# Reordering VectorE's work within slots, spreading its long runs, and inverting grouped softmax sums on VectorE in an 8-core encoder block

### What is the reference?

```python
h = rms_norm(x, norm_mix)                      # x (2, 8192, 1024) f32
aq, ak, av, bq, bk, bv, ga, gb = split_cols(h @ w_in)
# grouped attention: 8 query heads, 2 key/value heads, head size 64
aq = apply_rope(rms_norm(aq, q_norm_a), ang_axial); ak = apply_rope(rms_norm(ak, k_norm_a), ang_axial)
oa = softmax(aq @ ak.T / 8) @ av
# differential attention: 4 heads, two maps each, value size 128
ob = (softmax(bq1 @ bk1.T / 8) - lam * softmax(bq2 @ bk2.T / 8)) @ bv
ob = rms_norm(ob, subln_b) * (1.0 - lambda_init)
y = sigmoid(ga) * (oa @ w_proj_a) + sigmoid(gb) * (ob @ w_proj_b)
x = x + y @ w_out
h = rms_norm(x, norm_ffn)
x = x + (silu(h @ w_gate_ffn) * (h @ w_up_ffn)) @ w_down_ffn     # D_FF 2816
return rms_norm(x, norm_final)
```

### What does the change do?

1. In each slot VectorE's list is sorted: first what reads job banks, then the end of a chunk (EV), then the rest (LATE).
2. At the end of a chunk of kind A VectorE copies the two sums as well, inverts them in four pieces of 128 columns in four slots, and multiplies in a fifth. ScalarE's logarithm and exponential are gone, and with them its semaphores.
3. The eight products of XN, eight in one slot before, take a slot each; the query rope is cut into QB and QR. The products of the norms (H, OUT) start four slots later during attention, some of them in every second slot.
4. Gates run quarter by quarter within each half of the 16 feature blocks, start 6 slots earlier, and their inputs are loaded 16 slots apart. Several distances between jobs are changed, and the products of quarter 3 are laid differently between the down products of quarter 2.

```diff
 def gate_items():
-    return [Item("G", (qc, fb), 8, 0) for fb in range(16) for qc in range(4)]
+    return [Item("G", (qc, 8 * half + fb), 8, 0) for half in range(2) for qc in range(4) for fb in range(8)]
...
-    for o in range(4):
-        out += [down[o]] + mix[4 * o:4 * o + 4]
-    return out + out_items(3) + down[4:] + up_items(3) + down_items(3)
+    for o in range(3):
+        out += [down[o]] + mix[6 * o:6 * o + 6]
+    return out + out_items(3) + down[3:] + up_items(3) + down_items(3)
...
     if k == "QA":
-        return xn_slot(plan, key[0]) + 10 if key[1] == 0 else after("QB", (key[0], key[1] - 1), 1)
+        return xn_slot(plan, key[0]) + 12 if key[1] == 0 else after("QB", (key[0], key[1] - 1), 1)
     if k == "G":
-        return W1 + 16
+        return W1 + 10
     if k == "WO" and key == (1, 0):
-        return after("NL", (0,), 32)
+        return after("NL", (0,), 48)
...
     if k == "GT" and key[1] == 0:
-        return after("NF", (key[0],), 17)
+        return after("NF", (key[0],), 19)
...
-                if it is not None and it.last is not None and s == it.last + 6:
+                if it is not None and it.last is not None and s == it.last + (4 if s > FULL + 8 else 6):
                     specials.append(Item(norm, (qc,), 1, s))
...
         if s % 64 == 2:
-            plan.whole[s] = jobs = take(room if in_b else min(room, 4), s, False, False, two)
+            plan.whole[s] = jobs = take(room, s, False, False, two)
...
+def norm_slot(kind, qc, e, c):
+    if e + 12 >= FULL:
+        return e + 8 + c
+    return e + 12 + (c if kind == "NF" and qc < 2 else 2 * c)
+
+LATE = ("XN", "QR", "D0", "D1", "D2", "D3", "OB", "H", "OUT", "SS", "RV", "AF")
...
-        dve[xn_slot(plan, i)].append(("XN", i))
+        for c in range(8):
+            dve[xn_slot(plan, i) + c].append(("XN", (i, c)))
...
-        sp[W1].append(("XG", i))
+        sp[W1 + 16 * i].append(("XG", i))
...
+    for c in range(NCH):
+        dve[64 * c + 66].append(("EV", c))
+        if CHUNKS[c][0] == "A":
+            for i in range(4):
+                dve[64 * c + 68 + i].append(("RV", (c, i)))
+            dve[64 * c + 72].append(("AF", c))
+    for row in dve:
+        row.sort(key=lambda x: 1 if x[0] == "EV" else 2 if x[0] in LATE else 0)
...
 def values_half(g, f, p, n, m, half, start, stop):
     p.wait_ge(f.v_o, c)
-    p.wait_ge(f.a_o, a_before(c))
...
 def att_scalar(g, f, a, s0, s1):
-            if s % 64 == 2:
-                a.wait_ge(f.p_pv, 64 * (c + 1))
-                a.wait_ge(f.v_fin, c)
-                a.e.activation(out=f.lt1[0:64, :], in_=g.PS[2][64:128, 0:512], func=AF.Ln)
-                a.e.activation(out=f.lt1[64:128, :], in_=g.PS[2][0:64, 512:1024], func=AF.Ln).then_inc(f.a_o, 1)
-            elif s % 64 == 3:
-                a.wait_ge(f.a_o, a_before(c) + 1)
-                a.e.activation(out=f.lt1[:], in_=f.lt1[:], func=AF.Exp, scale=-1.0).then_inc(f.a_r, 1)
...
 def att_vector(g, f, v, s0, s1):
                     v.e.tensor_copy(f.o1[0:64, :], g.PS[2][0:64, 0:512])
-                    v.e.tensor_copy(f.o1[64:128, :], g.PS[2][64:128, 512:1024]).then_inc(f.v_o, 1)
+                    v.e.tensor_copy(f.o1[64:128, :], g.PS[2][64:128, 512:1024])
+                    v.e.tensor_copy(f.lt1[0:64, :], g.PS[2][64:128, 0:512])
+                    v.e.tensor_copy(f.lt1[64:128, :], g.PS[2][0:64, 512:1024]).then_inc(f.v_o, 1)
...
+            if what == "RV":
+                c, i = it
+                v.wait_ge(f.v_o, c + 1)
+                v.e.reciprocal(f.lt1[:, 128 * i:128 * i + 128], f.lt1[:, 128 * i:128 * i + 128]).then_inc(f.v_r, 1)
+                continue
+            if what == "AF":
+                kind, j, qc = CHUNKS[it]
+                v.wait_ge(f.v_r, 4 * a_before(it) + 4)
                 v.e.tensor_tensor(out=f.oaT[qc][:, j, :], in0=f.o1[:], in1=f.lt1[:], op=ALU.mult).then_inc(f.v_fin, 1)
```

More of the change, by code:

```diff
@@ L630, in make_plan @@
             specials.append(it)
-        for c in [c for c in BCH if ("L2", c) in plan.at and plan.at[("L2", c)].last is not None and plan.at[("L2", c)].last + 18 == s]:
+        for c in [c for c in BCH if ("L2", c) in plan.at and plan.at[("L2", c)].last is not None and plan.at[("L2", c)].last + 22 == s]:
             specials.append(Item("MS", c, 1, s))
@@ L652, in make_plan @@
             continue
-        if not queue and later and not cur and s > ((plan.at[("G", (3, 15))].last or s) + 8 if len(later) < 2 else W1):
+        if not queue and later and not cur and s > ((plan.at[("G", (3, 15))].last or s) + 12 if len(later) < 2 else W1):
             queue = later.pop(0)
@@ L701, in build_slots @@
             dve[e + 1].append(("QB", it))
+            dve[e + 3].append(("QR", it))
             dve[e + 5].append(("QP", it))
@@ L731, in build_slots @@
             for c in range(8):
-                dve[e + 8 + c].append(("H", (it.key[0], c)))
+                dve[norm_slot(kind, it.key[0], e, c)].append(("H", (it.key[0], c)))
         elif kind == "NL":
@@ L736, in build_slots @@
             for c in range(8):
-                dve[e + 8 + c].append(("OUT", (it.key[0], c)))
-                sp[e + 9 + c].append(("OUT", (it.key[0], c)))
+                x = norm_slot(kind, it.key[0], e, c)
+                dve[x].append(("OUT", (it.key[0], c)))
+                sp[x + 1].append(("OUT", (it.key[0], c)))
         elif kind == "GT":
@@ L758, in build_slots @@
         if b in QAT:
-            last = max(tm, xn_slot(plan, QAT[b]))
+            last = max(tm, xn_slot(plan, QAT[b]) + 8)
             assert r + 4 <= xn_slot(plan, QAT[b])
@@ L778, in build_slots @@
     for qc in range(4):
-        sp[done("G", (3, 15)) + 4 if qc == 0 else XR2 if qc == 2 else done("NL", (0 if qc == 1 else 1,)) + 18].append(("XR", qc))
+        sp[done("G", (3, 15)) + 4 if qc == 0 else XR2 if qc == 2 else done("NL", (0 if qc == 1 else 1,)) + 32].append(("XR", qc))
         for o in range(8):
@@ L1134, in att_scalar @@
             a.e.activation(out=f.P[n % RP][:], in_=g.PS[n % 2][:], func=AF.Exp, scale=0.125).then_inc(f.a_p, 1)
-        c = s // 64 - 1
-        if 0 <= c < NCH and CHUNKS[c][0] == "A":
-            if s % 64 == 2:
-                a.wait_ge(f.p_pv, 64 * (c + 1))
-                a.wait_ge(f.v_fin, c)
-                a.e.activation(out=f.lt1[0:64, :], in_=g.PS[2][64:128, 0:512], func=AF.Ln)
-                a.e.activation(out=f.lt1[64:128, :], in_=g.PS[2][0:64, 512:1024], func=AF.Ln).then_inc(f.a_o, 1)
-            elif s % 64 == 3:
-                a.wait_ge(f.a_o, a_before(c) + 1)
-                a.e.activation(out=f.lt1[:], in_=f.lt1[:], func=AF.Exp, scale=-1.0).then_inc(f.a_r, 1)
         for what, it in ACT_AT[s]:
@@ L1186, in att_vector @@
     for s in range(s0, s1):
[L1187 to L1190, removed]
+        for what, it in DVE_AT[s]:
+            if what == "EV":
+                c = it
                 v.wait_ge(f.p_pv, 64 * (c + 1))
@@ L1193, in att_vector @@
                 v.wait_ge(f.v_fin, c)
-                if kind == "A":
+                if CHUNKS[c][0] == "A":
                     v.e.tensor_copy(f.o1[0:64, :], g.PS[2][0:64, 0:512])
-                    v.e.tensor_copy(f.o1[64:128, :], g.PS[2][64:128, 512:1024]).then_inc(f.v_o, 1)
+                    v.e.tensor_copy(f.o1[64:128, :], g.PS[2][64:128, 512:1024])
+                    v.e.tensor_copy(f.lt1[0:64, :], g.PS[2][64:128, 0:512])
+                    v.e.tensor_copy(f.lt1[64:128, :], g.PS[2][0:64, 512:1024]).then_inc(f.v_o, 1)
                 else:
@@ L1199, in att_vector @@
                     v.e.tensor_copy(f.o2[:], g.PS[2][:, 512:1024]).then_inc(f.v_o, 1)
-            elif s % 64 == 4 and kind == "A":
-                v.wait_ge(f.a_r, a_before(c) + 1)
+                continue
+            if what == "RV":
+                c, i = it
                 v.wait_ge(f.v_o, c + 1)
+                v.e.reciprocal(f.lt1[:, 128 * i:128 * i + 128], f.lt1[:, 128 * i:128 * i + 128]).then_inc(f.v_r, 1)
+                continue
+            if what == "AF":
+                kind, j, qc = CHUNKS[it]
+                v.wait_ge(f.v_r, 4 * a_before(it) + 4)
                 v.e.tensor_tensor(out=f.oaT[qc][:, j, :], in0=f.o1[:], in1=f.lt1[:], op=ALU.mult).then_inc(f.v_fin, 1)
-        for what, it in DVE_AT[s]:
+                continue
             if what in ("H", "OUT"):
@@ L1224, in att_vector @@
                 k = g.k
-                i = it
+                i, c = it
                 b = KORD.index(OWN[i])
@@ L1230, in att_vector @@
                 v.wait_ge(k.d_n, 16 * (i - 1))
-                for c in range(8):
-                    ins = v.e.scalar_tensor_tensor(out=k.xn[:, c, :], in0=k.xf[:, c * 512:(c + 1) * 512], scalar=g.gains[:, c:c + 1], in1=k.rr[:], op0=ALU.mult, op1=ALU.mult)
-                ins.then_inc(k.v_xn, 1)
+                ins = v.e.scalar_tensor_tensor(out=k.xn[:, c, :], in0=k.xf[:, c * 512:(c + 1) * 512], scalar=g.gains[:, c:c + 1], in1=k.rr[:], op0=ALU.mult, op1=ALU.mult)
```

(7 more changed lines are left out.)

### What does the profiler show before the change?

The page is one execution under the profiler, slowest core; times in us unless marked ns, Lnnn a source line. Parts: engine busy times, 40 slices in busy tenths (PEclk is TensorE's granted clock), DMA queues, the critical chain, the costliest instruction groups (busy, mean ns, idle before and its releaser), DMA issues.

```text
span 3064.9 us, 65621 instructions; the slowest of 8 cores (3029.7 to 3064.9 us)
## 1 busy us (share of the span) xinstructions
PE 2797.4 (91%) x23319; PEld 1300.0 (42%) x23376; DVE 1139.7 (37%) x1691; ACT 2291.8 (75%) x2612; POOL 400.2 (13%) x371
## 2 busy tenths in 40 slices
PE   4898988899999989999988999998999989999887
PEld 3674434444444433444333444433444433434433
DVE  5883445333333312222234333233311133334543
ACT  2567988899999988888777888877999978771111
POOL 2351122124434200000000000000000000000000
PEclk8778999999999999999999999999999999999998
DMA  6673344265454433333433333345111234345553
GB/s 174 190 236 108 87 107 91 70 154 140 116 135 118 103 128 91 97 107 103 128 109 92 108 116 115 107 121 154 42 53 49 87 114 107 112 141 142 158 148 121
DMA packets 162328, 358.60 MB, mean 117 GB/s; under 512 B 21728, under 2 KB 56864, under 8 KB 152736
## 3 DMA queue, kind: packets, MB, share of 16 engines
q1 hardware_dynamic: 152880, 308.66, 32.6%
q0 software_dynamic: 9136, 45.74, 8.2%
HBM read 343.16 MB, written 68.30 MB: 134 GB/s over the span
## 4 chain that ended last, share of the span: by engine, by line
PE 79%; DVE 6%; DMA 6%; issue 5%; ACT 3%; SPq 1%; POOL 0%; DVEq 0%; ACTq 0%; POOLq 0%
PE ps L1067 35%; PE ps L983 9%; PE ps L1048 8%; PE ps L967 7%; PE ps L966 7%; PE ps L982 4%; PE ps L998 4%; ACT P L1134 2%; PE ps L190 1%; DMA xf<-x_T 1%; PE ps L197 1%; DMA rrn<-r_scr 1%; DMA lt<-m_scr 1%; DVE x2T L1214 1%; DMA r_scr<-rp 1%
## 5 line engine op out<-in xcount | busy, mean ns | idle before, releaser
L1134 ACT ACTIVATE P<-ps 128x1024 bf16<-128x1024 f32 x2048 | 2021.8, 1028 | 340.8 <-PE ps L966 222.9
L983 PE MATMUL ps<-P,VA 64*128 64x512 bf16 x4096 | 967.0, 384 | 3.3 <-DVE o L1196 3.3
L982 PE MATMUL ps<-P,vb 64*128 64x512 bf16 x4096 | 963.4, 382 | 1.0 <-DVE o L1199 1.0
L1067 PE MATMUL ps<-yT,W 64*128 64x512 bf16 x1840 | 471.6, 377 | 3.4 <-DVE acc L1303 3.3
L967 PE MATMUL ps<-qc,KA 64*128 64x512 bf16 x2048 | 416.0, 384 | 52.9 <-ACT P L1134 42.2
L966 PE MATMUL ps<-qc,kb 64*128 64x512 bf16 x2048 | 426.9, 381 | 14.7 <-ACT P L1134 12.8
L983 PEld LDWEIGHTS ps<-P,VA 64*128 64x128 bf16 x4096 | 340.3, 95 | 112.0 <-issue 20.0
L1303 DVE TENSOR_TENSOR acc<-acc,ps 128x512 f32<-128x512 f32 x240 | 165.0, 687 | 555.8 <-PE ps L998 555.7
L982 PEld LDWEIGHTS ps<-P,vb 64*128 64x128 bf16 x4096 | 321.9, 95 | 96.2 <-issue 35.0
L1067 PE MATMUL ps<-aT,W 64*128 64x512 bf16 x1148 | 299.6, 380 | 8.2 <-DMA W<-w_scr 8.0
L1067 PE MATMUL ps<-xb,Wkb 64*128 64x512 bf16 x992 | 258.0, 381 | 11.4 <-DVE kt L1277 11.2
(11 more groups left out here) (198 smaller groups left out, 2714.9 us busy)
## 6 DMA issues: line engine op xcount, KB each, us to landing
W<-w_scr SPq DMA_DIRECT2D x352, 256.0 KB, 3.0
kb<-k_scr SPq DMA_DIRECT2D x128, 256.0 KB, 3.0
vb<-v_scr SPq DMA_DIRECT2D x128, 256.0 KB, 3.7
kxf<-x_T SPq DMA_DIRECT2D x14, 2048.0 KB, 13.5
w_scr<-w_all POOLq DMA_DIRECT2D x100, 256.0 KB, 5.0
xf<-x_T SPq DMA_DIRECT2D x16, 1024.0 KB, 10.2
oaT<-x_T SPq DMA_DIRECT2D x16, 1024.0 KB, 10.6
ktb<-tab_b SPq DMA_DIRECT2D x16, 512.0 KB, 4.5
```

The source lines that it names most:

```text
L982: return p.e.matmul(out, lhsT=f.vb[i % 4][r, (kt % 8) * 128:(kt % 8 + 1) * 128], rhs=rhs, start=start, stop=stop)
L983: return p.e.matmul(out, lhsT=g.VA[r, kt, 64 * m:64 * m + 128], rhs=rhs, start=start, stop=stop)
L1067: ins = p.e.matmul(bank_ap(g, it.bank), lhsT=lhsT, rhs=rhs, start=start, stop=last)
L1134: a.e.activation(out=f.P[n % RP][:], in_=g.PS[n % 2][:], func=AF.Exp, scale=0.125).then_inc(f.a_p, 1)
```

### How long did it take before?

| what | value |
|---|---|
| median of 3 runs | 3084.69 us (3071.8 to 3481.12) |
| profiled execution | 3066.03 us, span 3064.9 us (core 4) |
| spans of the cores | 3029.7 to 3064.9 us, granted clock 0.955 to 0.961 |
| PE busy | 2797.4 us (91%) |
| ACT busy | 2291.8 us (75%), of it exponentials (L1134) 2021.8 us, 2048 of 1028 ns |
| DVE busy | 1139.7 us (37%) |
| POOL busy | 400.2 us (13%) |
| chain that ended last | PE 79%, DVE 6%, DMA 6%, issue 5%, ACT 3% |

### Did it help?

Change in run time: -3.5%.

| | before | after |
|---|---|---|
| runs, us | 3071.8, 3084.69, 3187.77, 3481.12 | 2966.3, 2973.17, 3261.43, 3382.07 |
| ratio of undisturbed runs | 1 | 0.9647, 95% interval 0.9548 to 0.9747 |
| profiled execution, us | 3066.03 | 2973.17 |
| spans of the cores, us | 3029.7 to 3064.9 | 2945.4 to 2971.8 |
| granted clock of the cores | 0.955 to 0.961 | 0.968 to 0.975 |

Two of the four runs of either kernel were disturbed, with one die or both at a lower clock; the medians over all runs (3136.23 and 3117.3 us) mix both kinds and can't be compared, so the ratio is the result: 3.5% faster, some 93 us between the two profiled executions.

What follows compares the result with a forecast made beforehand. The prediction took TensorE to bound the kernel nearly everywhere, with only its idle time to win. From 3084.7 us it took 25 (exponentials) and 20 (job banks), added 8 (PS[2] later), and gave about 3048 us, range 3005 to 3088.

Steps and rivals of the forecast that it cites:

- within 2%: Whole kernel: the measured time stays within 2% of the time before, chance 0.71.
- That TensorE bounds and only its idle time can be won: Whole kernel: TensorE, busy 2797.4 of 3064.9 us, bounds nearly everywhere; no matmuls are removed, so only idle time is winnable.
- ScalarE's three instructions: Grouped chunk ends: dropping two logarithms and one exp, 1807 ns at each of 16, recovers about 25 of 42.2 us.
- PS[2] free later: Grouped chunk ends: four VectorE copies free PS[2] 1.05 us later, 17 us over 16 ends; half charged, 8 us.
- Order within the slot and shorter bursts: VectorE's slots: reading job banks first and cutting bursts recovers 11.2 us and similar shorter waits, some 20 us together.
- Gate order and distances: Plan of jobs: new gate order and changed distances move jobs in time but not their number; put at zero.
- The way to the other side: Grouped ends: 128-column reciprocals take 3.3 us, holding job banks 9 us each, about 3200 us; slower by over 2%: 0.07.

### Why was the prediction right about the direction and wrong about the size?

The prediction was 1.2% faster (3048 of 3084.7 us). The measured ratio is 0.9647, 3.5%; the two runs of the changed kernel behind it took 2966.3 and 2973.17 us, below the range of 3005 to 3088, and "within 2%", given 0.71, was missed.

**The main cause.** TensorE stops less, and each longer stop had also cost it its clock. Within attention its gaps fell from 145.6 to 85.6 us and its stretches at 1.2 GHz from 17 to 5.5 a core (92.2 to 25.6 us; the difference is worth some 33 us, as the same matmuls take twice as long there); attention got 86 us shorter with the same matmuls. Three parts of the change share this. With the old plan of jobs put back alone, attention grew by 53 us (some 10 us less in that kernel's other runs); with the inversion back on ScalarE alone, by 23.5 us; with VectorE's old order in each slot alone, by 23 us.

**That TensorE bounds and only its idle time can be won: right in kind, incomplete.** The prediction took idle time as the only prize, and of that it named 53 us of waits (42.2 for exponentials, 11.2 for VectorE's reading of banks) where TensorE's gaps in attention came to 146. In the kernel before, a stop of 4.4 us at a chunk's end was followed by 5 us at granted clock 0.51, 26 matmuls where 47 fit at full clock. Two more copies of 0.69 us at each of 16 ends, 22 us of extra stop, made attention 41 us longer and brought the half-clock stretches around those ends from 3.5 to 14 a core. So the sum lacked a whole term, some 33 us in this change. (The Trainium skill, "TensorE: Matmul & The Clock Gate", section "HAM oscillation — how this bites in real kernels", describes waits between bursts of matmuls that make the next burst start at the lower clock; this trace agrees, with 0.51 behind the 4.4 us stop.)

**ScalarE's three instructions, 1.8 us at all 16 grouped ends, 25 us recovered: the size came out by luck, the reason was another.** With the inversion put back on ScalarE attention lost 23.5 us, but 22.4 of them in the five chunks (12, 25 to 28) that begin with loads of ScalarE's tables, 1283 ns each: one for the logarithm, one back for the next tanh. With both loads ScalarE had 4.4 us of extra work there (1.8 + 2 x 1.28), and those chunks lost 4.5 us each; the chunks with the other eleven ends lost nothing (1.4 us less in all). No run has the logarithm without the loads, so that they make the difference rests on this place and size. The prediction summed the instructions that compute and did not look for table loads, which none of its rows held. (The Trainium skill, "ScalarE: Activation LUTs", section "What ACT_TABLE_LOAD costs", gives about 1283 ns for the load, and the trace agrees; it adds 1380 ns for a drain, but here the second load began 0.02 us behind the end of the logarithm before it.)

**PS[2] free later, 8 us charged: too little by half.** TensorE's waits for the copies at grouped ends went from 3 to 21 us, 18 more and close to the 17 that the prediction had first worked out and then halved. Over the same stretch the score matmul's wait for ScalarE fell from 40.8 to 14.2 us.

**Order within the slot and shorter bursts, 20 us: undersized.** With VectorE's old order put back alone, attention lost 23 us, though 5.6 of them in chunks 19 to 22, where the kernel before loses nothing. With norm products, the products of the input (XN), the query rope and the gate input loads back in bursts it lost 32 us: 13 in chunk 11, where the loads stand, and at most 4 by XN and the rope. One stall of 9.5 us for a late bank read in the kernel before was missing from the 11.2 us that the prediction counted; the longest of that kind is 6.7 us in the changed kernel.

**Gate order and distances, put at zero because they move jobs without changing their number: this is the step that failed most.** The number is indeed the same, 1120 matmuls of whole jobs after attention in both plans. But how much VectorE and the DMA queues have to do in a slot decides how long TensorE waits there. The whole old plan cost 53 us, some 28 of them by its bursts of norm products and gate loads and by difference the other 25 by order and distances, less up to 10 us for a slow execution. The loads are the clearest part: four of them issued in one slot held the first weight tile back, and TensorE waited 8.0 us for it in the kernel before, 1.2 us in the changed one, and 12.8 us at a DMA share of 0.99 when the bursts were put back. The row of 8.0 us was in the trace before the prediction and was left out of the sum.

**The way to the other side, reciprocals in proportion to their columns (3.3 us each): did not happen.** They took 0.90 us, less than a slot. Yet the extra load on VectorE is not free: in chunks 0 to 4, where it also serves keys and values, the inversion on ScalarE was 4.5 us quicker.

**Open.** Of the old plan's 53 us some 15 to 25 lie in the distances, the gate order or what a plan of both does together; no run divides them. The parts don't add up either: put back one by one they cost 23.5, 23 and 53 us, 100 in all, where the whole change won 86 in attention. The inversion alone, on the kernel before, gave a ratio of 0.9894 (0.9788 to 1.0), which isn't clear of no gain.

### What carries over to other kernels?

Where TensorE bounds a kernel at 90% busy, count its stops over two microseconds one by one and price each at its length plus the matmuls that run at half clock behind it, not at its share of the busy time. Before pricing a function of ScalarE, look at what stands around it in order of time: here the two table loads around the logarithms (2.6 us) took longer than the three instructions themselves (1.8 us). And when a plan leaves the number of jobs alone, ask what else is issued in the same slots: a burst of loads ahead of a small one, or a run of long VectorE instructions ahead of a bank read, becomes a stop of TensorE.

### What did the runs show that was not expected?

A stop of TensorE and the half clock go together closely. Over the eight kernels and eight cores each, gaps between matmuls in attention, and how many had a half-clock stretch starting during them or within 3.5 us behind:

```
gap, us      number    with a half-clock stretch
0.8 to 1.5     818        29
1.5 to 2.2     448       118
2.2 to 3.2     347       252
over 3.2       380       376
```

- Of the gaps of 3.2 us or more all but 4 were followed by half clock; of those under 1.5 us, 29 in 818 were. In between it went either way, and the same kernel takes a different number of stretches on each core: 15 to 21 in the kernel before, 4 to 6 in the changed one. All 744 half-clock stretches began at such a gap, none in unbroken work. The changed kernel's cores also differ less in time through attention, 2411 to 2428 us against 2487 to 2514.
- A VectorE reciprocal of 128 columns took 0.90 us and one of 8 columns out of PSUM 0.21 us: 5.7 ns a column between them (an estimate, as one reads SBUF and the other PSUM), against 1.3 ns a column for a plain copy of 512 (0.69 us).
